# Experts ordered by their token count, the 15 smallest of 31 run in blocks of 32 token columns on four column tiles

**Profiler page.** The page is one execution under the profiler, slowest core; times in us unless marked ns, Lnnn a source line. Parts: engine busy times, 40 slices in busy tenths (PEclk is TensorE's granted clock), DMA queues, the critical chain, the costliest instruction groups (busy, mean ns, idle before and its releaser), DMA issues.

```text
span 2910.3 us, 34525 instructions
## 1 busy us (share of the span) xinstructions
PE 2800.7 (96%) x13162; PEld 1888.5 (65%) x13162; DVE 1467.8 (50%) x3147; ACT 485.7 (17%) x979; POOL 112.3 (4%) x149
## 2 busy tenths in 40 slices
PE   4989999999999999999999999999999999999998
PEld 3555455555555554554587668688888867576897
DVE  6764111444442121111368965567664789755666
ACT  1222100122211010000012041120110120411211
POOL 0000000000000000000100002000000000021000
PEclk9979999999999999999999999999999999999999
DMA  8567999999999999999954314343331644145442
GB/s 345 218 246 276 374 415 411 410 407 401 404 402 403 407 375 421 415 410 413 370 191 168 145 59 172 139 145 116 116 116 58 235 176 147 50 159 195 167 174 87
DMA packets 109667, 752.35 MB, mean 259 GB/s; under 512 B 13024, under 2 KB 13408, under 8 KB 22464
## 3 DMA queue, kind: packets, MB, share of 16 engines
q1 hardware_dynamic: 92736, 682.66, 59.0%
q0 software_dynamic: 9696, 52.72, 4.9%
q10 hardware_dynamic: 7072, 14.76, 1.3%
HBM read 739.84 MB, written 10.24 MB: 258 GB/s over the span
## 4 chain that ended last, share of the span: by engine, by line
PE 86%; DVE 9%; DMA 2%; issue 1%; ACT 1%; POOL 0%; DVEq 0%; SPq 0%; ACTq 0%; POOLq 0%
PE ps L701 16%; PE ps L1026 14%; PE ps L1422 9%; PE ps L1428 9%; PE ps L935 8%; PE ps L1189 8%; PE ps L713 5%; PE ps L931 3%; PE ps L1386 2%; DVE area L2338 2%; PE ps L1374 1%; PE ps L733 1%; DMA ring<-stream 1%; PE ps L762 1%; PE ps L1036 1%
## 5 line engine op out<-in xcount | busy, mean ns | idle before, releaser
L701 PE MATMUL ps<-area,ring 128*128 128x256 f32 x2432 | 534.0, 382 | 1.4 <-ACT area L3053 1.1
L701 PEld LDWEIGHTS ps<-area,ring 128*128 128x128 f32 x2432 | 465.7, 192 | 67.8 <-ACT area L3053 1.5
L1026 PE MATMUL ps<-ring,area 128*64 128x512 f32 x1784 | 395.5, 595 | 3.4 <-DMA ring<-stream 3.4
L1026 PEld LDWEIGHTS ps<-ring,area 128*64 128x64 f32 x1784 | 125.2, 137 | 268.5 <-issue 257.4
L935 PE MATMUL ps<-area,ring 128*128 128x256 f32 x1024 | 226.5, 379 | 0.0
L935 PEld LDWEIGHTS ps<-area,ring 128*128 128x128 f32 x1024 | 192.1, 190 | 24.9
L1189 PE MATMUL ps<-ring,area 128*64 128x512 f32 x872 | 196.3, 599 | 4.3 <-ACT area L2966 4.3
L2338 DVE SCALAR_TENSOR_TENSOR area<-area,cols 128x256 f32<-128x256 f32 x480 | 198.8, 478 | 1.1
L713 PE MATMUL ps<-ring,area 128*128 128x512 f32 x448 | 194.8, 595 | 0.0
L1422 PE MATMUL ps<-ring,area 128*128 128x256 f32 x768 | 173.0, 379 | 0.0
L1422 PEld LDWEIGHTS ps<-ring,area 128*128 128x128 f32 x768 | 145.7, 190 | 19.7
(11 more groups left out here) (412 smaller groups left out, 3010.0 us busy)
## 6 DMA issues: line engine op xcount, KB each, us to landing
ring<-stream SPq DMA_DIRECT2D x584, 1024.0 KB, 9.3
area<-stream SPq DMA_DIRECT2D x42, 1024.0 KB
area<-shared_modulation POOLq DMA_DIRECT2D x32, 1024.0 KB, 6.8
area<-modulation SPq DMA_DIRECT2D x16, 1536.0 KB, 6.5
expert_rows<-area ACTq DMA_DIRECT2D x62, 128.0 KB, 7.2
area<-stream POOLq DMA_DIRECT2D x4, 1024.0 KB, 15.0
area<-gain_rows POOLq DMA_DIRECT2D x5, 512.0 KB, 4.0
x<-x_tiles ACTq DMA_DIRECT2D x1, 1024.0 KB, 12.6
```

What stands on the lines that cost most here:

```text
L701: i = mm(ps[:, b, 0:n], w[:, k % 4, j * P:(j + 1) * P], rhs(k), start=(k == 0), stop=(k == 4 * kgs - 1))
L1026: i = mm(ps[half(h), bank, :], xT[:, k % 4, half(k // 4)], w[:, 2 * (k % 2) + h, :], start=False, stop=(k == KD - 1))
```

**Starting point.**

| | before |
|---|---|
| median of 3 runs | 2906.67 us |
| span of the profiled execution | 2910.3 us |
| TensorE (PE) busy | 2800.7 us (96%) |
| VectorE (DVE) busy | 1467.8 us (50%) |
| ScalarE (ACT) busy | 485.7 us (17%) |
| moved by DMA | 752.35 MB, mean 259 GB/s |
| loads of the weight ring | 584 of 1024.0 KB, 9.3 us to landing |
| chain that ended last | PE 86%, DVE 9%, DMA 2% |

**Computes.**

```python
def moe_ffn(h, w_router, b_router, w_gate_up, b_gate_up, w_down, b_down):
    logits = (h @ w_router) + b_router
    top_val, top_idx = lax.top_k(logits, TOP_K)          # TOP_K = 4 of N_EXPERTS = 32
    gates = jax.nn.softmax(top_val, axis=-1)
    ...
    def expert_block(args):
        xe, e = args
        gu = xe @ w_gate_up[e] + b_gate_up[e]
        g = jnp.minimum(gu[:, :D_FF], SWIGLU_LIMIT)
        u = jnp.clip(gu[:, D_FF:], -SWIGLU_LIMIT, SWIGLU_LIMIT)
        act = (u + 1.0) * (g * jax.nn.sigmoid(SWIGLU_ALPHA * g))
        return act @ w_down[e] + b_down[e]
    ...
# second block, for each of its layers, the context's part (needed by the layer after it)
    pc = hc @ w_in[l]
    ...
    yc = mixer_merge(pc, attn_c, w_attn_o[l], ..., w_out[l])
```

**Patch.** VectorE sorts experts 1 to 31 by count on the chip (a table of 32x32 comparisons), and the blocks run in a new order: even blocks 2 to 30 take the 15 experts with the lowest counts, odd blocks 1 to 29 the next 15, block 31 the one with the highest. The 15 even blocks are narrow: 32 token columns, so four column tiles of 32 work side by side, each on 256 output columns. Vector and scalar operations on such a block have 256 columns where they had 512, the gather fetches 128 rows of 256 values, and the store of outputs is four transfers of 32 rows. A narrow block has four places for heavy context products (A, A2, B, B2), the others keep two, and the 50 products are spread evenly over the places. A count over 32 in a narrow block sets the flag.

```diff
+def narrow(e):
+    return 0 < e < LASTB and e % 2 == 0
...
+HEAVY_PLACES = ("A", "A2", "B", "B2")
...
+            passed += 1
+            quota = -(-passed * len(HEAVY) // (slots + 1))
...
+            def slim_product(tag, e, k, bank, src, ci, start):
+                w = expert_chunk(e, ci, k % 2 == 0)
+                for m in range(4):
+                    i = mm(ps[fourth(m), bank, 0:256], src[:, k % 2, fourth(k // 2)], w[:, 2 * (k % 2) + m // 2, 256 * (m % 2):256 * (m % 2) + 256],
+                           start=start, stop=(k == KD - 1))
+                return i
...
-                for k in range(KD):
+                for k in range(KD if slim else 0):
+                    i = slim_product(tag, e, k, APART, actT, 8 + k // 2, k == 0)
+                    if k % 2:
+                        i.then_inc(*mark("weights_used", (tag, "chunk", 8 + k // 2)))
+                for k in range(0 if slim else KD):
...
-            def busiest():
...
+            def picked(dst, table):
+                TT_(grid2, grid, across(table), ALU.mult).then_inc(*mark("vector_steps"))
+                dve.wait_ge(*last("vector_steps"))
+                V.tensor_reduce(dst, grid2, AX, ALU.add).then_inc(*mark("vector_steps"))
...
+            def arrange():
+                keys, rank, high, ordered, room, gap = (small[:, n, :] for n in range(6))
+                STT(keys, counts, float(NE), iotae, ALU.mult, ALU.add).then_inc(*mark("vector_steps"))
...
+                TT_(grid, across(keys), down(keys), ALU.is_lt).then_inc(*mark("vector_steps"))
...
+                V.tensor_reduce(rank, grid, AX, ALU.add).then_inc(*mark("vector_steps"))
...
+                TT_(grid, across(posn), down(iotae), ALU.is_equal).then_inc(*mark("vector_steps"))
...
+                picked(ordered, iotae)
+                V.tensor_copy(order[:, 0:NE], ordered).then_inc(*mark("vector_steps"))
                 V.tensor_copy(flag[:, 0:1], stat("over")).then_inc(*mark("vector_steps", "flag"))
...
+                for t in range(TT):
+                    picked(slotp[:, :, t], slot[:, 0:NE, t])
+                picked(onehotp, onehot[:, 0:NE])
...
+                    elif narrow(n):
+                        nc.gpsimd.indirect_dma_start(xes[n % 2][:, 0:256], None, rows_q, bass.IndirectOffsetOnAxis(ap=slot_at[:, n % 2:n % 2 + 1], axis=0)).then_inc(inputs_came[n % 2], 16)
...
+                    for m in range(4 if slim else 0):
+                        act.dma_start(rows_y[rows_at(e):rows_at(e) + SLIM, 256 * m:256 * m + 256], ysb[SLIM * m:SLIM * m + SLIM, 0:256]).then_inc(rows_stored, 16)
...
                 for ci in range(CPE):
                     if ci == 8:
-                        context(e, "A")
-                        context(e, "B")
+                        for place in HEAVY_PLACES:
+                            context(e, place)
```

More of the change, by code:

```diff
@@ L119, with stores_before, rows_at, heavy_places @@
          + [("wo", i) for i in range(4)])
-PLACES = ("A", "l1", "B", "l2", "l3")
-MOMENT = {"A": 0, "l1": 1, "B": 2, "l2": 3, "l3": 5}
+PLACES = ("A", "l1", "A2", "B", "l2", "B2", "l3")
+MOMENT = {"A": 0, "l1": 1, "A2": 2, "B": 3, "l2": 4, "B2": 5, "l3": 7}
+HEAVY_PLACES = ("A", "A2", "B", "B2")
 STORED = NE - 1
+def stores_before(e):
+    return sum(4 if narrow(b) else 2 for b in range(min(e, STORED)))
+def rows_at(e):
+    return 0 if e == 0 else 48 * e + (32 if narrow(e) else 16)
+def heavy_places(e):
+    if e == START:
+        return ("B",)
+    return HEAVY_PLACES if narrow(e) else ("A", "B")
 def _place():
@@ L146, in _place @@
     heavy = list(HEAVY)
+    slots = sum(len(heavy_places(e)) for e in range(START, NBLK))
+    passed = 0
     for pos in range(first, (NBLK + 8) * len(PLACES)):
@@ L198, in _plan @@
         for ci in range(CPE):
-            for w in "AB" if ci == 8 else "":
+            for w in HEAVY_PLACES if ci == 8 else ():
                 if (e, w) in PLACE:
@@ L204, in _plan @@
     for e in range(NBLK, NBLK + 8):
-        for w in "AB":
+        for w in HEAVY_PLACES:
             if (e, w) in PLACE:
@@ L482, in build @@
         counts = v(B1 + 13717, NE)
-        most = v(B1 + 13749, 8)
+        slotp = v(B1 + 13157, NE, TT)
+        posn = v(B1 + 13397, NE)
+        caps = v(B1 + 13429, NE)
+        onehotp = v(B1 + 13717, NE)
+        grid = v(12800, NE, NE)
+        grid2 = v(7168, NE, NE)
+        small = v(13824, 8, NE)
+        at_part = v(7168, TT, TOPK, NE)
         came = [v(at_, D) for at_ in (25088, 26112, 18880, 19904)]
@@ L917, in context_heavy @@
                 key = ("C",) + step
-                b = claim("context_second" if second else "context", key)
+                b = claim("context_second" if second and HEAVY.index(step) % 2 else "context", key)
                 if step == ("cg", 0):
@@ L999, in work @@
                         totals_begin(e)
-                    if step and place in "AB":
-                        context_heavy(step, place == "B" and e < STORED)
+                    if step and place in HEAVY_PLACES:
+                        context_heavy(step, e < STORED)
                     elif step:
@@ L1019, in half, with fourth, slim_project, slim_biases @@
                 return slice(CAP * h, CAP * h + CAP)
+            def fourth(m):
+                return slice(SLIM * m, SLIM * m + SLIM)
+            def slim_product(tag, e, k, bank, src, ci, start):
[4 more added lines that the diff above has]
+                return i
+            def slim_project(tag, e, name, bank, first):
+                for k in range(KD):
+                    i = slim_product(tag, e, k, bank, xT, first + k // 2, False)
+                    if k % 2:
+                        i.then_inc(*mark("weights_used", (tag, "chunk", first + k // 2), *([(tag, name)] if k == KD - 1 else [])))
+            def slim_biases(tag, before):
+                pe.wait_ge(*before("row"))
+                for bank, n in ((GATE, 0), (UP, 2)):
+                    for m in range(4):
+                        r = slice(NE * (n + m // 2), NE * (n + m // 2) + NE)
+                        i = mm(ps[fourth(m), bank, 0:256], pickrow[r, 0:SLIM], bgu[r, 256 * (m % 2):256 * (m % 2) + 256], start=True, stop=False)
+                i.then_inc(*mark("biases_added", (tag, "bias")))
             def project(tag, e, name, bank, first):
@@ L1051, in find_rows @@
                     pe.wait_ge(*at(("found", n - 1)))
+                if narrow(n):
+                    for t in range(TT):
+                        i = mm(ps[:, XROW, 0:1], selw[:, t, :], stat("double", TT)[:, t:t + 1], start=(t == 0), stop=(t == TT - 1))
+                    i.then_inc(*mark("places_full", ("places", n)))
+                    return
                 if n == LASTB:
@@ L1067, in turn_rows @@
                     pe.wait_ge(*at((tag, "xe")))
-                for c in range(4):
+                for c in range(2 if narrow(n) else 4):
                     i = nc.tensor.transpose(ps[:, TURN, c * P:(c + 1) * P], xes[n % 2][:, c * P:(c + 1) * P], ident)
@@ L1144, in expert @@
                     pe.wait_ge(*before("y"))
-                biases(tag, before)
-                project(tag, e, "gate", GATE, 0)
+                slim = sums and narrow(e)
+                if slim:
+                    slim_biases(tag, before)
+                    slim_project(tag, e, "gate", GATE, 0)
+                else:
+                    biases(tag, before)
+                    project(tag, e, "gate", GATE, 0)
                 if e:
@@ L1179, in expert @@
                 pe.wait_ge(*at((tag, "act")))
-                for c in range(4):
+                for c in range(2 if slim else 4):
                     i = nc.tensor.transpose(ps[:, GATE, c * P:(c + 1) * P], actb[:, c * P:(c + 1) * P], ident)
@@ L1753, in _ @@
             dve.wait_ge(*last("vector_steps"))
[L1755 to L1764, removed]
+            iotae = con("iotae", NE)
@@ L1765, in exchanged @@
+            across = lambda a: a.unsqueeze(1).to_broadcast([P, NE, NE])
+            down = lambda a: a.unsqueeze(2).to_broadcast([P, NE, NE])
+            def picked(dst, table):
+                TT_(grid2, grid, across(table), ALU.mult).then_inc(*mark("vector_steps"))
                 dve.wait_ge(*last("vector_steps"))
-                V.tensor_reduce(moved_, temp, AX, ALU.add).then_inc(*mark("vector_steps"))
+                V.tensor_reduce(dst, grid2, AX, ALU.add).then_inc(*mark("vector_steps"))
@@ L1767, in exchanged @@
                 dve.wait_ge(*last("vector_steps"))
-                TT_(temp, each(busy), last_.to_broadcast([P, n, NE]), ALU.mult).then_inc(*mark("vector_steps"))
+            limits, bases = small[:, 6, :], small[:, 7, :]
+            def arrange():
+                keys, rank, high, ordered, room, gap = (small[:, n, :] for n in range(6))
+                STT(keys, counts, float(NE), iotae, ALU.mult, ALU.add).then_inc(*mark("vector_steps"))
                 dve.wait_ge(*last("vector_steps"))
```

(46 more changed lines are left out.)

119 lines of the change are left out of this document (69 added, 50 removed).

**Forecast.** The prediction took the weight stream to become the limit of the expert stage. Its terms, -25 (stream rate), -4 (fewer bytes) and +7 (sort), gave about -22 us: 2884 us, with 2852 to 2910 us in 8 of 10 cases.

**Effect.** The edit cost 1.1% of the run time.

The kernel with the change takes 2938.4 us (2932.96 to 2942.94, 4 runs), against 2905.75 us for the kernel before in the same runs: a ratio of 1.0112, 95% interval 1.0098 to 1.0127. That is 33 us more, where 22 us less had been forecast.

A forecast was written before the change was run, and what follows sets the result against it.

The forecast's parts named there:

- TensorE and the weight stream are both full before the change: Expert stage: 21.4 us of products per 64-column block, DMA always busy at 393 to 414 GB/s, PE idle 3 to 5 us in 200.
- Four column tiles overlap and halve the products of 15 blocks: Narrow expert blocks: column time halves if four tiles really overlap, taking about 15 x 10.5 = 158 us from PE.
- Most of that turns into waits for weights: Expert stage: the stream becomes the limit; about 25 us gained from 405 to 414 GB/s, 4 us from smaller row transfers.
- The sort costs 6 to 8 us: Sort on VectorE: some eleven passes over 1024 elements, about 15 us for the exchange's 8 us or so; charged 6 to 8 us.
- The bytes of the context products stay: Expert stage: 12 MB an expert and the 50 context chunks still have to be streamed; no term for their placing.
- The last block and everything behind it keep their length: Last, wide expert block and all work after it: length unchanged, no term in the sum.
- The strongest way to the other side: Expert stage: stream already at best rate, PE's savings all waits, clock falls, sort and small transfers add 10 us: 2917 us; slower 0.15.

**Why the prediction was wrong.**

The main cause of the slower time is the new placing of the 50 context products (each with 1 MB of weights) between the products of the experts, which the prediction did not cost at all. With the sort and the narrow blocks kept and the products set back to their old places the kernel took 2890.5 us; with the full change 2938.4 us, 47.9 us more. With 64 columns in all blocks the same placing cost 41.4 us (2956.7 for 2915.3 us), so it does not need the narrow blocks. The loss is the sum of three parts: the sort +8.2, the narrow blocks -24.8, the places +47.9, together 31.3 us. They start from 2907.1 us, which the kernel before took beside the run of the sort alone.

- **TensorE and the weight stream are both full before the change.** TensorE set the pace: with half the bytes of each expert chunk left out, the kernel before took 2903.8 us for 2906.6. The stream was close behind it, as the next steps show.
- **Four column tiles overlap and halve the products of 15 blocks, some 158 us of PE time.** Right in kind: the down products take 3.66 us for 7.09, 1.94 times the rate. With half of each expert chunk left out of the load, blocks 1 to 30 of the full change took 978.9 us, against 1123.0 us for the same placing with 64 columns and full loads: 144 us. The Trainium skill, in "TensorE: Matmul & The Clock Gate" under "Measured speedup vs the span model", gives three column tiles of 32 a speedup of 2.38. The trace agrees in kind: narrower tiles, more of them side by side, shorten the same product.
- **Most of that turns into waits for weights; 25 us are left from a better rate of the stream and 4 us from fewer bytes.** Right as a mechanism. The size came out by luck: 24.8 us (2890.5 us, against 2915.3 with the sort and 64 columns) for 29, from two terms that both missed. The rate over blocks 1 to 30 rose only from 407 to 412 GB/s, where 405 to 414 had been assumed; that is some 15 us, an estimate from the bytes and rates of the two profiles. The bytes of that stretch fell from 439.5 to 434.5 MB, which is some 12 us at 412 GB/s. Among blocks 1 to 30 of the kernels with full loads none ran above 423 GB/s. The Trainium skill, in "DMA: Bandwidth & Descriptors" under "Where 436 GB/s comes from", puts the ceiling of the ports at 435.2 GB/s; no block here comes closer to it than those 423.
- **The sort costs 6 to 8 us.** Right: 8.2 us, measured with the sort alone.
- **The bytes of the context products stay, so their placing needs no term.** This step failed, and it is the one that turned the sign: the term put at nothing measured 47.9 us. Two things were overlooked; this is the first. The new places cost PE time of their own. Two more products, of 7.1 us each, stand ahead of the last block. And small steps, the transposes and short products of the context above all, come too soon behind the VectorE and ScalarE work they need: over blocks 1 to 30 PE waited 33.2 us for these two engines, against 12.5 us with the old places, 11.2 us of it at the softmax. Its clock was lower too, 0.93 for 0.95, and the same narrow products took 209.6 instead of 195.2 us. With 64 columns this is nearly all there is, since PE waits only 5.8 us for the stream there.
- **The same step, its second side: how evenly the ring of weights empties.** With narrow blocks PE waits over 80 us for the stream with either placing (82.7 us with the new, 84.4 with the old), so there was room to hide the extra time above, and none of it was hidden. A context product holds PE for 7.1 us and frees one slot of the ring, which has seven of 1 MB each. Four in one block (one expert) let all seven slots fill and the DMA engines pause: block 2 ran at 341 GB/s with a DMA share of 0.84, where the three blocks behind it reach 420. Four blocks of the new schedule hold three or four products; they ran at 335 to 371 GB/s, and at 412 to 420 with the old places. Two more blocks, with two and one, ran at 371 and 368 GB/s for 417, because PE stood waiting for a small step instead of freeing slots. Counted from the start of block 1, the new places are 23.6 us behind the old at the start of block 16. Half of it (11.8 us) is there at the start of block 8, behind two of the full blocks; the other half comes in blocks 8 to 15, none of which holds over two.
- **The last block and everything behind it keep their length.** The lengths came out, 75.1 us for 74.4 and 1438 us for 1442, but they hide a miss: the last block held two context products less than before and was no shorter for it. These had covered the time in which PE waits for VectorE's chain, so its length stayed and the two products came on top elsewhere. Keeping at most two products in a block but moving 49 ahead of the last block cost 23.5 us (2914.1 for 2890.5 us), 13.6 us of it in blocks 1 to 30 and 15.2 us in the last block. Allowing up to four in a block, with 47 ahead, cost 29.9 us (2920.4 us); of that 12.8 us lie in one block with two products, behind a wait for VectorE of 7.9 us. The two costs sum to 53.4 us, the full change has 47.9, so they overlap.
- **The strongest way to the other side: a stream already at its best, 2917 us.** With the old places the rate of the stream still rose, so the way named was not the one taken. The waits and the fallen clock it mentions are there, but with the old places the kernel gains in spite of them (clock 0.95, 2890.5 us).

Moving one context product of each narrow block between its gate and up products, with nothing else altered, brought the full change from 2938.4 to 2911.2 us. The waits for VectorE and ScalarE did not fall (35.3 for 33.2 us), so these 27 us hang on how evenly the ring empties. The last block of the kernel with two places and 49 products ahead takes 89.6 us, against 75.1 us in the full change: VectorE waits there 10.1 us for gathered rows of the experts, for 3.4 us, and another 7.5 us for ScalarE. What stays open: why those rows come later there; and how the 47.9 us divide exactly between full blocks and small steps, as no run changes one without the other.

**What to carry to other kernels.**

When one engine's work shrinks until the stream is the limit, a bounded ring must be emptied evenly: work that uses few chunks per microsecond belongs between bursts that use many, not in a clump behind them. A schedule is a cost of its own: if a change alters where filler work stands, price it alone, and look first at what the filler was covering where it stood and at the small steps that move with it. Equal totals of waits do not show that the stream is innocent: here PE waited as long for weights with the good placing as with the bad one. Where a change bundles a faster inner product with a new schedule, try the product with the old schedule; here that was 1.6% faster than the bundle.

**What was not expected of the hardware.**

- A share near 1.00 of the DMA engines is no proof that they set the pace: at 0.99 and 406 GB/s in the kernel before, leaving out half of each expert chunk gained 2.8 us; at 0.97 and 397 GB/s in the kernel after it gained 124.6 us.
- The clock fell although no single wait was long: in block 26, shown above, 16 records of a chunk took 1.07 us up to the fourth wait for the ring (0.77, 1.64, 1.87 and 1.33 us) and 1.93 us behind it, at a granted clock of 0.50 (1.2 GHz), and the first context product took 8.97 us instead of 7.07. Over blocks 1 to 30 the granted clock was 0.93, where it was 1.00 before.
- Four tiles of 32 columns ran at nearly twice the rate of two of 64 (3.66 us for 7.09) although they need twice as many weight loads; the loads (110 ns each for 137) did not show as time of their own.
